# Weights, keys and states laid out in DRAM in the order in which they are moved, in a hybrid decoder step

**Profiler page.** How to read it: one execution, slowest core, us unless ns; L and a number is a source line. 1 busy time by engine, 2 the same in 40 slices (tenths; PEclk the granted TensorE clock), 3 DMA queues, 4 the chain that set the end, 5 groups by cost and what they waited for, 6 DMA issues and landing times.

```text
span 2936.6 us, 26684 instructions
## 1 busy us (share of the span) xinstructions
PE 1934.3 (66%) x10129; PEld 1224.6 (42%) x10129; DVE 1594.2 (54%) x2987; ACT 280.3 (10%) x442; POOL 1315.3 (45%) x1160
## 2 busy tenths in 40 slices
PE   6889857938868776567667758678247864453533
PEld 2379613427836335354245227363125433350100
DVE  5253386574933646768312147875961738766033
ACT  1111000111100010000100110001100000000000
POOL 0000013442643655656334235556754675467774
PEclk8889979967879887677789879789578986676876
DMA  7520687963789896767998869789888998899997
GB/s 262 206 97 1 212 301 254 327 230 121 250 277 330 306 339 212 254 208 250 341 343 331 308 241 335 265 301 398 292 280 342 407 386 296 277 355 385 409 410 311
DMA packets 303193, 840.72 MB, mean 286 GB/s; under 512 B 46030, under 2 KB 57214, under 8 KB 303068
## 3 DMA queue, kind: packets, MB, share of 16 engines
q0 software_dynamic: 165888, 604.05, 56.5%
q1 hardware_dynamic: 126612, 230.60, 22.2%
q10 hardware_dynamic: 10568, 4.38, 0.6%
HBM read 828.63 MB, written 10.31 MB: 286 GB/s over the span
## 4 chain that ended last, share of the span: by engine, by line
PE 31%; DVE 25%; DMA 21%; POOL 11%; issue 7%; ACT 3%; PEld 1%; SPq 0%; ACTq 0%; DVEq 0%; PEldq 0%; POOLq 0%
PE psum L1939 29%; DVE arena L1126 9%; POOL arena L720 8%; DVE arena L1106 7%; DMA arena<-in_peer_v,idx_v 7%; POOL wring L720 2%; DMA wring<-in_peer_wq 2%; DMA wring<-in_ada_w 2%; DMA wring<-in_gla_w_in 2%; DMA wring<-in_rw_w_rkv 2%; DMA out<-arena 1%; DVE hT L1106 1%; PE psum L1957 1%; DMA hc<-in_peer_v,idx_v 1%; DMA wring<-in_peer_v,idx_u 1%
## 5 line engine op out<-in xcount | busy, mean ns | idle before, releaser
L720 POOL DMA_INDIRECT arena<-in_peer_u,idx_u x560 | 730.3, 1304 | 1058.8 <-DVE acts L1126 498.8
L1939 PE MATMUL psum<-arena 128*32 128x512 f32 (+6 forms) x3662 | 622.0, 569 | 436.9 <-DMA arena<-in_peer_v,idx_v 170.9
L1126 DVE CUSTOM_DVE_ANT_0 arena<-arena,hc 128x1024 f32<-128x1024 f32 x544 | 644.3, 1224 | 83.6 <-DMA arena<-in_peer_u,idx_u 57.1
L720 POOL DMA_INDIRECT arena<-in_peer_v,idx_v x428 | 424.2, 991 | 463.4 <-PE psum L1939 341.4
L1939 PEld LDWEIGHTS psum<-arena 128*32 128x32 f32 (+2 forms) x3662 | 325.0, 171 | 659.5 <-issue 467.1
L1939 PE MATMUL psum<-pick,ident 128*128 128x256 f32 x1038 | 263.5, 409 | 47.2 <-DVEq L1385 37.7
L1939 PE MATMUL psum<-wring,arena 128*32 128x512 f32 (+3 forms) x728 | 216.3, 677 | 79.4 <-DMA wring<-in_peer_v,idx_v 42.4
L1939 PEld LDWEIGHTS psum<-pick,ident 128*128 128x128 f32 x1038 | 206.3, 204 | 134.9 <-issue 57.0
L1939 PE MATMUL psum<-hT,wring 128*128 128x128 f32 (+3 forms) x1824 | 238.0, 293 | 23.3 <-DMA wring<-in_peer_wq 13.6
L1939 PEld LDWEIGHTS psum<-hT,wring 128*128 128x128 f32 (+1 forms) x1824 | 225.8, 198 | 46.3 <-issue 21.3
L1939 PE MATMUL psum<-wring,hT 128*128 128x512 f32 (+1 forms) x480 | 192.4, 560 | 14.5 <-DMA wring<-in_gla_w_in 10.9
(11 more groups left out here) (234 smaller groups left out, 1785.8 us busy)
## 6 DMA issues: line engine op xcount, KB each, us to landing
wring<-in_ada_w SPq DMA_DIRECT2D x24, 2048.0 KB
wring<-in_peer_wq SPq DMA_DIRECT2D x24, 2048.0 KB
wring<-in_rw_w_rkv SPq DMA_DIRECT2D x12, 2048.0 KB
wring<-in_gla_w_in SPq DMA_DIRECT2D x12, 2048.0 KB
wring<-in_rw_wo SPq DMA_DIRECT2D x6, 2048.0 KB
wring<-in_gla_wo SPq DMA_DIRECT2D x6, 2048.0 KB
vring<-mod_d SPq DMA_DIRECT2D x20, 512.0 KB
arena<-in_peer_u,idx_u POOLq DMA_INDIRECT x560, 6.2
```

Source lines behind the costliest of these rows:

```text
L720: pool.indirect_dma_start(slot(s, n), None, v_rows if side else u_rows, bass.IndirectOffsetOnAxis(index, 0)).then_inc(rows_landed[s], 16)
L1126: dve.tensor_tensor_reduce(slot(s, n), slot(s, n), hidden(li, t), 1.0, 0.0, MUL, ADD, acts[:, (3 * li + t) % 2, col:col + 1]).then_inc(row ...
L1939: return nc.tensor.matmul(out, lhsT, rhs, start=start, stop=stop)
```

**Old kernel.**

| | before |
|---|---|
| median of 3 runs | 2939.84 us (2929.86 to 2946.71) |
| the profiled execution | 2938.69 us |
| its span in the profile | 2936.6 us |
| mean granted TensorE clock | 0.802 |
| PE / PEld / DVE / ACT / POOL busy | 66% / 42% / 54% / 10% / 45% |
| moved by DMA | 840.72 MB, 286 GB/s over the span |
| gathers (q0, software_dynamic) | 604.05 MB in 165888 packets, 56.5% of 16 DMA engines' time |
| plain transfers (q1, hardware_dynamic) | 230.60 MB in 126612 packets, 22.2% |
| chain that ended last | PE 31%, DVE 25%, DMA 21%, POOL 11%, issue 7%, ACT 3% |

**Computes.**

```python
D_MODEL = 1024; SEQ = 256; DEC_BATCH = 8; DEC_SEQ = 4
RWKV_HEAD = 64; RWKV_H = 16          # lora ranks 64, 64, 128
GLA_H = 4; GLA_DK = 128; GLA_DV = 256
PEER_HEADS = 8; PEER_NKEYS = 128; PEER_QDIM = 256; PEER_TOPK = 16

def _trunk(x, c, rwkv_S, rwkv_shift, gla_S, P):
    for li in range(2):
        mod = silu(c) @ P['ada_w'][li] + P['ada_b'][li]             # ada_w: 1024 x 6144 each layer
        sh1, sc1, gt1, sh2, sc2, gt2 = split(mod, 6)
        hm = _rmsnorm(x, P['norm1_g'][li]) * (1.0 + sc1) + sh1
        if li == 0:    # r, k, v = mix @ w_rkv (3 x 1024 x 1024); loras w1/w2, a1/a2, g1/g2; scan over S; @ w_o
            out, shf, S = _rwkv7_mix(hm, rwkv_shift, rwkv_S, ...)
        else:          # q, k, v, r, al = split(h @ w_in) (1024 x 3088); chunked scan over S; @ w_o
            out, S = _gla_mix(hm, gla_S, ...)
        x = x + gt1 * out
        hc = _rmsnorm(x, P['norm2_g'][li]) * (1.0 + sc2) + sh2
        x = x + gt2 * _peer(hc, P['peer_wq'][li], P['peer_subkeys'][li], P['peer_u'][li], P['peer_v'][li])
    return _rmsnorm(x, P['final_g']), rwkv_S, rwkv_shift, gla_S

def _peer(xt, wq, subkeys, u, v):
    q = (xt @ wq).reshape(T, PEER_HEADS, 2, 128)                    # wq: 1024 x 2048
    s = einsum('thpk,hpnk->thpn', q, subkeys)
    ...                                                             # top 16 of each half, top 16 of the sums
    act = gelu(einsum('thed,td->the', take(u, expert), xt))
    return einsum('the,thed->td', softmax(sc) * act, take(v, expert))
```

**Change tried.** The host cuts each weight into blocks of 512 columns and stores every block as 128 rows (one for each partition) of 8 x 512 numbers, so that a block is read as 128 runs of 16 KB. The three low-rank weights become one array of 128 rows of 8 x 256 numbers, loaded by one transfer in place of three. The keys become 128 rows of 8 KB for each layer, the RWKV states 64 rows of 2 KB for each sample and half of the heads, and the GLA states 128 rows of 8 KB for each head; the two state outputs of the sample are written in the same order and put back by the host after the launch. The 16 columns of `gla_w_in` beyond the six blocks are an array of their own. What is moved, when it is issued, and where it lands in SBUF stay as they were; the gathers, the modulation rows and the vectors are not touched.

```diff
--- before.py
+++ after.py
@@ -458,8 +458,8 @@
...
                 b = free_buffer()
-                cols = src.shape[1]
-                sp.dma_start(wring[:, b, :, 0:cols], src.rearrange("(k p) n -> p k n", p=P)).then_inc(weight_loaded[b], 16)
+                cols = src.shape[1] // KD
+                sp.dma_start(wring[:, b, :, 0:cols], src.rearrange("p (k n) -> p k n", k=KD)).then_inc(weight_loaded[b], 16)
                 return b
@@ -491,7 +491,7 @@
...
                 for j in range(2 * k, 2 * k + 2):
-                    parts_buffer[li, k] = weight(a["ada_w"][li][:, j * 512:(j + 1) * 512])
+                    parts_buffer[li, k] = weight(a["ada_w"][li, j])
 
@@ -507,13 +507,11 @@
...
             def lora_inputs():
-                for src, lo in ((a["rw_w1"], 0), (a["rw_a1"], 64), (a["rw_g1"], 128)):
-                    cols = src.shape[2]
-                    sp.dma_start(lora1[:, :, lo:lo + cols], src[0].rearrange("(k p) n -> p k n", p=P)).then_inc(lora_loaded, 16)
+                sp.dma_start(lora1, a["lora1"].rearrange("p (k n) -> p k n", k=KD)).then_inc(lora_loaded, 16)
 
...
                 for j in halves:
-                    weight(a["rw_w_rkv"][0, i][:, j * 512:(j + 1) * 512])
+                    weight(a["rw_w_rkv"][0, i, j])
 
@@ -522,19 +520,19 @@
...
                 sp.wait_ge(region_free, w.next(region_free))
-                sp.dma_start(sk[:, :, :], a["peer_subkeys"][li].rearrange("h s n k -> n (h s) k")).then_inc(keys_loaded, 16)
+                sp.dma_start(sk[:, :, :], a["peer_subkeys"][li].rearrange("n (i k) -> n i k", i=HP)).then_inc(keys_loaded, 16)
 
...
                 for j in range(4):
-                    weight(a["peer_wq"][li][:, j * 512:(j + 1) * 512])
+                    weight(a["peer_wq"][li, j])
 
...
                 for j in range(2):
-                    weight(src[:, j * 512:(j + 1) * 512])
+                    weight(src[j])
 
...
                 for j in blocks:
-                    weight(a["gla_w_in"][0][:, j * 512:min((j + 1) * 512, 3088)])
+                    weight(a["gla_w_in"][j] if j < 6 else a["gla_w_low"])
 
@@ -593,15 +591,13 @@
...
                             for b in range(2):
-                                sp.dma_start(s0_stage[0:RK, b * 512:(b + 1) * 512].rearrange("v (h k) -> v h k", k=RK),
-                                             a["state_rwkv_S"][0, 2 * q + b, hh * HALF_H:(hh + 1) * HALF_H].rearrange("h v k -> v h k"),
-                                             ).then_inc(s0_loaded, 16)
+                                sp.dma_start(s0_stage[0:RK, b * 512:(b + 1) * 512], a["state_rwkv_S"][2 * q + b, hh]).then_inc(s0_loaded, 16)
                 vec(row("rw_lnx_w"))
...
                     mod(li, k)
-                out_weights(a["rw_wo"][0])
+                out_weights(a["rw_wo"])
                 keys(0)
@@ -631,7 +627,7 @@
...
             def head_state(h):
-                return a["state_gla_S"][0, :, h].rearrange("b k v -> k b v"), gS0[h % 2].rearrange("p (b v) -> p b v", b=DEC_B)
+                return a["state_gla_S"][h], gS0[h % 2]
 
@@ -640,14 +636,14 @@
...
                 _, s0 = head_state(h)
-                sp.dma_start(G_s[0, :, h].rearrange("b k v -> k b v"), s0).then_inc(gla_state_stored[h % 2], 16)
+                sp.dma_start(G_s[h], s0).then_inc(gla_state_stored[h % 2], 16)
 
...
             mod_vec(0, 5)
-            out_weights(a["gla_wo"][0])
+            out_weights(a["gla_wo"])
             gla_out(0)
@@ -921,8 +917,7 @@
...
                         for e in range(2):
-                            act.dma_start(S_s[0, 2 * q + e, hh * HALF_H:(hh + 1) * HALF_H].rearrange("h v k -> v h k"),
-                                          state_out[i][0:RK, e * 512:(e + 1) * 512].rearrange("v (h k) -> v h k", k=RK)).then_inc(state_stored[i], 16)
+                            act.dma_start(S_s[2 * q + e, hh], state_out[i][0:RK, e * 512:(e + 1) * 512]).then_inc(state_stored[i], 16)
                             nst[i] += 16
@@ -2015,7 +2010,7 @@
...
                 n = len(tiles)
-                nlora[0] += 48
+                nlora[0] += 16
                 pe.wait_ge(lora_loaded, nlora[0])
@@ -2519,14 +2514,13 @@
...
 
-_INS = ["x_prompt", "x_sample", "state_rwkv_S", "state_rwkv_shift", "state_gla_S", "c_prompt", "c_sample",
-        "ada_w", "ada_b", "norm1_g", "norm2_g", "final_g",
-        "rw_mu", "rw_w_rkv", "rw_w0", "rw_w1", "rw_w2", "rw_a0", "rw_a1", "rw_a2", "rw_g1", "rw_g2",
-        "rw_kk", "rw_ka", "rw_rk", "rw_lnx_w", "rw_lnx_b", "rw_wo",
-        "gla_w_in", "gla_wa2", "gla_ba", "gla_gnorm", "gla_wo",
-        "peer_wq", "peer_subkeys", "peer_u", "peer_v"]
+_INS = ["x_prompt", "x_sample", "state_rwkv_shift", "c_prompt", "c_sample",
+        "ada_b", "norm1_g", "norm2_g", "final_g",
+        "rw_mu", "rw_w0", "rw_w2", "rw_a0", "rw_a2", "rw_g2",
+        "rw_kk", "rw_ka", "rw_rk", "rw_lnx_w", "rw_lnx_b",
+        "gla_wa2", "gla_ba", "gla_gnorm", "peer_u", "peer_v"]
 _OUTS = [(1, 256, 1024), (8, 4, 1024), (1, 1, 16, 64, 64), (1, 1, 1024), (1, 1, 4, 128, 256),
-         (1, 8, 16, 64, 64), (1, 8, 1024), (1, 8, 4, 128, 256)]
+         (DEC_B, 2, RK, HALF_H * RK), (1, 8, 1024), (GH, GK, DEC_B * GV)]
 
@@ -2534,13 +2528,35 @@
...
 
+    def tiled(w, n=512):
+        v = w.reshape(w.shape[:-2] + (KD, P, w.shape[-1] // n, n))
+        v = np.moveaxis(v, -2, -4)
+        v = np.swapaxes(v, -3, -2)
+        return v.reshape(v.shape[:-2] + (KD * n,))
+
+    laid = {name: inputs[name] for name in _INS}
+    for name in ("ada_w", "rw_w_rkv", "peer_wq"):
+        laid[name] = tiled(inputs[name])
+    for name in ("rw_wo", "gla_wo"):
+        laid[name] = tiled(inputs[name][0])
+    laid["gla_w_in"] = tiled(inputs["gla_w_in"][0][:, 0:3072])
+    laid["gla_w_low"] = tiled(inputs["gla_w_in"][0][:, 3072:3088], 16)[0]
+    laid["lora1"] = tiled(np.concatenate([inputs[name][0] for name in ("rw_w1", "rw_a1", "rw_g1")], axis=1), 256)[0]
+    keys = inputs["peer_subkeys"]
+    laid["peer_subkeys"] = keys.transpose(0, 3, 1, 2, 4).reshape(2, NKEYS, HP * keys.shape[4])
+    laid["state_rwkv_S"] = inputs["state_rwkv_S"].reshape(DEC_B, 2, HALF_H, RK, RK).transpose(0, 1, 3, 2, 4).reshape(DEC_B, 2, RK, HALF_H * RK)
+    laid["state_gla_S"] = inputs["state_gla_S"][0].transpose(1, 2, 0, 3).reshape(GH, GK, DEC_B * GV)
+
     nc = bacc.Bacc("TRN2", target_bir_lowering=False, num_devices=1)
     arrays, aps = {}, {}
-    for name in _INS:
-        v = np.ascontiguousarray(inputs[name])
+    for name, v in laid.items():
+        v = np.ascontiguousarray(v)
         arrays["in_" + name] = v
...
     r = run_bass_kernel_spmd(nc, [arrays], core_ids=[0])
-    return tuple(r.results[0][f"out_{i}"] for i in range(len(_OUTS)))
+    y_p, y_s, S_p, sh_p, G_p, S_s, sh_s, G_s = (r.results[0][f"out_{i}"] for i in range(len(_OUTS)))
+    S_s = S_s.reshape(DEC_B, 2, RK, HALF_H, RK).transpose(0, 1, 3, 2, 4).reshape(1, DEC_B, RH, RK, RK)
+    G_s = G_s.reshape(GH, GK, DEC_B, GV).transpose(2, 0, 1, 3)[None]
+    return (y_p, y_s, S_p, sh_p, G_p, np.ascontiguousarray(S_s), sh_s, np.ascontiguousarray(G_s))
```

**Effect.** The edit saved 1.4% of the run time.

| | before | changed |
|---|---|---|
| median (lowest to highest) | 2942.85 us (2929.86 to 2946.71, 4 runs) | 2897.37 us (2886.75 to 2906.98, 4 runs) |
| ratio, 95% interval | | 0.9861 (0.9821 to 0.9902) |
| span of the profiled execution | 2936.6 us | 2898.0 us |
| mean granted TensorE clock | 0.802 | 0.807 |
| plain transfers (q1): packets, share | 126612, 22.2% | 28756, 20.8% |

A forecast was written before the change was run, and what follows sets the result against it. The prediction took weight transfers through two buffers to bound the kernel where the change acts. About 24 us from rate and short runs plus 15 us from sharing made about 39 us, giving 2901 us, range 2850 to 2942 us.

The forecast's parts named there:

- The kernel stands on blocks with only two buffers: Where the change acts: weight transfers limit; same bytes at the same moments, block waits 7.75 to 13.02 us alone.
- the rate: Plain weight transfers: longer runs about 4% faster, about 26 us of engine time, 15 us of it counted as gain.
- the sharing: Blocks beside gathers: longer packets raise their share, four waits of 18 to 21 us lose 8 to 10 us each; 15 us kept.
- Low-rank weights, keys and states: Short runs: low-rank weights gain about 3 us, twice; keys and states about 6 us, half seen by the chain.
- The discount: Beside gathers: engines are full, gathers come later by as much; of some 36 us, and as much again elsewhere, 15 us kept.
- The last 260 us: End of the kernel: full of gathers at 401 GB/s, so it hardly changes.
- The rival: DMA engines: 16 KB runs hold up gathers, GpSimd and VectorE stand longer than TensorE wins; about 2960 us; slower had chance 0.07.

**Why the prediction was right, and which of its terms were off.**

**The main cause.** The kernel became 1.4% faster (2942.85 to 2897.37 us; 0.9861, 0.9821 to 0.9902; repeated, 0.9857) above all because the weight blocks of 1024 x 512 numbers are read in runs of 16 KB in place of 2 KB. With the same host order but the blocks' runs cut to 2 KB by padding, the kernel took 2931.34 us against 2933.27 us of the kernel before, ratio 1.0001 (0.9977 to 1.0025): no gain was left that could be measured. With the same padding behind every 4 KB it was 0.9909, so the padding was not what cost; in both the short runs stayed relaid. With all but the blocks relaid it was 0.9977, and with the blocks alone 0.9939 (0.991 to 0.9967).

**How a longer run helps beside gathers.** The queue of the blocks and that of the gathers take turns packet by packet. In 2 us beside gathers of 4 KB rows, runs of 2 KB gave 148 packets of blocks to 149 of gathers, and so 0.30 to 0.54 MB; runs of 16 KB gave 44 to 38, and so 0.72 to 0.14 MB. A block whose transfer had stood on the chain for 18 to 21 us now has all but 0.03 MB of its 2.10 MB within about 7 us, inside the 14 us that TensorE works on the other buffer. The r, k, v products of the second tile fell from 99.7 to 86.0 us. Of these 13.7 us some 10.6 are standing (TensorE had waited 6.84 and 4.40 us for two blocks, and waits 0.3 us between blocks now), and some 3.4 are clock: the 32 matmuls behind each of the two waits took 15.73 and 15.60 us at a mean granted clock of 0.89 and 0.90, and take 13.98 us at 1.00 now that TensorE does not stand ahead of them. By the Trainium skill, "DMA: Bandwidth & Descriptors", section "Queues, rings and completion order", each DMA engine goes round its queues and drains a whole packet, typically 9 to 17 descriptors, before it switches. The traces agree on turns by packets, but not on the number: the profile's packets hold one run each (a mean of 2.0 KB for blocks before, 16 KB after), and gathers went between them all along the block.

**The prediction, step by step.**

- *The kernel stands on blocks with only two buffers, and only the rate and the sharing can change.* Right. Bytes were 840.72 MB in both, and the transfers were asked for in the same order.
- *Longer runs move about 4% faster: 26 us of engine time, 15 us on the chain.* The direction was right, the rate too small. From 22 to 30 us, with hardly anything but blocks under way, the mean went from 387 to 422 GB/s, 9%, and the packets beside gathers say the same (an estimate from their shares: 84 ns for 2 KB before, 611 ns for 16 KB, 76 ns for each 2 KB of it). The four waits for blocks at the start of the chain went from 39.2 to 37.1 us, 5%. The plain queue's packets took 652 us before and 612 us with the blocks alone relaid (21.1% of a span of 2900.7 us), so 40 us less. How much of it reached the end is known only for the first 204 us, where no gathers run (the first starts at 400 us): with the blocks alone relaid they became 5.6 us shorter (204.4 to 198.8, one profile each). The rest of the 15 us was not measured apart from the sharing. An estimate from the Trainium skill, "DMA: Bandwidth & Descriptors", section "Why small descriptors are slow (HBM only)", with 32 bytes a cycle and 3 cycles more for each packet, makes it 67 cycles for 2 KB and 515 for 16 KB, 4% less for the same bytes; the measured 9% is more than that, and why was not tried.
- *Low-rank weights, keys and states give about 9 us.* Not contradicted. With these alone relaid the ratio was 0.9977 (7 us, interval 0 to 14); with the states put back alone the changed kernel had 0.9893 and with the low-rank weights and keys put back 0.9874, against 0.9857 of the whole, which would be 16 us together, but neither difference is clear of the noise. What was not named is where the states can count: ScalarE waits for the state output before it can fill the buffer again, and that wait on the chain fell from 15.46 to 6.67 us (13.46 us with the states put back, 16.04 us with the blocks alone relaid).
- *Beside gathers, waits of 18 to 21 us lose 8 to 10 us each, but gathers come later by as much, so 15 us are kept.* The mechanism held, but both sizes in it were off. The two waits of the r, k, v stretch lost 13.7 us together, 6.9 each, not 8 to 10, and only with the clock that the prediction did not name. The discount was too heavy for one stage and fitted another. In the r, k, v stretch gathers did come later (VectorE's waits for them there rose from 12.8 to 22.5 us), but off the chain, and nothing was asked back that could be measured: with these 12 blocks alone relaid the whole kernel took 2918.15 us against 2931.59 us, 0.995 (0.9921 to 0.9978), about 15 us, between 6 and 23, as much as the stretch itself gained in that kernel (13.5 us) and as much as the prediction had kept for all stages. In the GLA stage of the second tile the waits of 18.16 and 18.85 us for blocks were replaced by four waits of 12 to 17 us (11 to 18 in a second profile) for rows of `peer_u`, and the stage went from 370.3 to 364.0 us only (360.6 in a second profile). Over the whole span VectorE's idle time for these gathers rose from 196.3 to 218.2 us, TensorE's for those of `peer_v` from 170.9 to 187.6.
- *The last 260 us, full of gathers, hardly change.* Right: the last stretch took 341.2 us before and 344.9 and 341.8 us in two profiles of the changed kernel.
- *The rival, gathers starved until the whole takes 2960 us.* It did not come about, though its mechanism is there: the 140 us behind the first GLA weights took 139.8 us before and 145.9 and 143.9 us after, and a wait for rows of `peer_u` on the chain there grew from 10.01 to 15.97 and 16.93 us. That is less than was won just ahead (271.9 to 264.1 and 259.9 us).

The sum was 39 us, for a measured 41 and 42 us by the two ratios and 45 and 36 us by the medians. That it came so near is in part luck. The two terms for the blocks, rate and sharing, made 30 us, half each; the blocks alone brought 18 us (10 to 26), and set against the short runs alone relaid they are worth 35 us. The split in halves is not confirmed: the r, k, v stage of one tile brought about the whole of the sharing's 15 us by itself, and of the rate's 15 us only the 5.6 us are known.

**What stays open.** Blocks alone (0.6%) and the rest alone (0.2%) make less than the whole (1.4%); taken out of the whole, the blocks are worth 1.2%. The intervals are about 0.3% wide to each side, and by quotients of medians the parts (0.8% and 0.2%) nearly add up to the whole repeated (1.2%), so it is not shown whether the parts help each other or whether this is the spread of the runs. Nor is it shown that 16 KB give more than 4 KB in the whole (0.9857 against 0.9909, intervals that overlap, from two sets of runs); in the r, k, v stretch it was 86.0 against 89.9 us. The mean granted clock rose a little, from 0.802 in 15 executions of the kernel before to 0.807 in the 6 of the changed kernel repeated; in the r, k, v stretch the lower clock came right behind the waits and went with them, elsewhere cause and effect were not told apart.

**What to carry to other kernels.**

When two DMA queues are busy together, count the packets of each in a window of a few us: if they go one for one, the length of the run sets the share, and a relayout on the host moves bandwidth to the transfer that the critical engine waits for. Before counting on it, look at what waits for the other queue: where TensorE was the limit (the r, k, v products) the gain was kept as far as could be measured (15 us, 6 to 23, for 13.5 us in the stage), where the chain then stood on gathers (the GLA stage of the second tile) the stage gained less, 6 to 10 us. A wait on the chain is not what it costs: of transfers of 20.9 and 18.5 us TensorE stood 6.8 and 4.4 us, and lost some 3.4 us more by the clock behind them. To tell layout from run length, pad the runs and keep the order, and pad at two lengths, so that the padding itself is ruled out: with 2 KB runs no gain was left here (1.0001), with 4 KB runs most of it (0.9909).

**What the runs showed of the hardware that I had not expected.**

- The turns are one packet for one packet even with a factor of four in size (44 packets of 16 KB to 38 of 4 KB in 2 us, and 39 of 2 KB of a third queue), so that gathers fell to 0.14 MB in 2 us, from 0.54 MB, while a block was under way.
- Plain loads in runs of 16 KB ran at a mean of 422 GB/s from 22 to 30 us, where 2 KB runs had 387, with single slices of 2 us up to 467. By the Trainium skill, "DMA: Bandwidth & Descriptors", section "Where 436 GB/s comes from", the ports' ceiling is 435 GB/s, and between HBM and SBUF the HBM side binds near 358, which is half of the 716 GB/s of a stack that two cores share. With one core running, both means here are above the second figure and below the first; single slices above 435 are no rate, since a packet of 16 KB counts whole in the slice it is put down to.
- A block's wait on the chain is longer than its bytes need: with 4 KB runs nearly all of the 528 packets took about 10 us of a wait of 16.24 us; the rest was the start and a tail in which 24 packets came in 4 us.
- After TensorE had stood 6.84 and 4.40 us for a block, the mean granted clock over the next 32 matmuls was 0.89 and 0.90, and they took 15.73 and 15.60 us in place of 13.97.
- Of the 16 stores of the RWKV states, the median from issue to landing stayed (5.8 us in runs of 256 bytes, 5.6 us in runs of 2 KB); the longest fell from 15.5 to 6.7 us, and that one was on the chain.
